# Query square sums of the delta rule: transpose, reduce and a folding product in place of one-column products

## The edit

The squares `sq` (128 x 512) are turned by VectorE in blocks of 32 x 32 into `q_blocks`, and VectorE sums each run of 32 columns into `q_part` (128 x 16). What is left is a sum over four groups of 32 partitions. TensorE does it with a constant `fold` (four unit matrices of 32, one above the other, 128 x 32) as the stationary operand and four columns of `q_part` as the moving one, once for each of the four blocks of 32 output partitions. `fold` moves from the second table of constants to the first, so it is there early.

The order changes as well. On VectorE the transpose stands after `silu2` of the values and ahead of `out_rows(h, 3)`, the reduction between `attention(g)` and `out_base(h)`, and `q_norm(g)` goes from ahead of `v_side(g)` to behind it. On TensorE the sums go from ahead of `v_rows(g)` to the end of the head's fill, directly ahead of `v_new(g, 0)`. ScalarE's squares of the next head wait for the transpose and no longer for the product.

```diff
+    parts["fold"] = np.tile(np.eye(BLK), (NBLK, 1))
...
+        q_blocks, q_part = sb("q_blocks", [P, T]), sb("q_part", [P, T // BLK])
...
             def q_squares(h):
                 act.wait_ge(s["seq_ready"], CONV[f"q{h}"] + 1)
-                act.wait_ge(s["qss_ps"], h) if h else act.wait_ge(s["k_sq"], CH * H)
+                act.wait_ge(s["q_turned"], h) if h else act.wait_ge(s["k_sq"], CH * H)
...
+            def q_turned(g):
+                dve.wait_ge(s["q_sq"], g + 1)
+                if g:
+                    dve.wait_ge(s["q_sums"], g)
+                dve.transpose(q_blocks[:, :], sq[:, :]).then_inc(s["q_turned"], 1)
+
+            def q_sums(g):
+                dve.wait_ge(s["q_turned"], g + 1)
+                if g:
+                    dve.wait_ge(s["qss_ps"], g)
+                dve.tensor_reduce(q_part[:, :], q_blocks[:, :].rearrange("p (b i) -> p b i", i=BLK), AX.X, ALU.add)\
+                    .then_inc(s["q_sums"], 1)
...
             k_sides(0)
             inv_t_64(0)
             base_turned(1)
+            q_turned(0)
             attention(0)
             v_side(0)
+            q_sums(0)
             q_norm(0)
...
                     k_sides(g)
                     silu2(f"v{g}", vT[:, :])
+                    q_turned(g)
                 out_rows(h, 3)
                 if ahead:
                     attention(g)
+                    q_sums(g)
                 out_base(h)
                 if ahead:
+                    v_side(g)
                     q_norm(g)
-                    v_side(g)
...
             def q_sums(g):
-                pe.wait_ge(s["q_sq"], g + 1)
+                pe.wait_ge(s["q_sums"], g + 1)
                 pe.wait_ge(s["l64_ev"], g + 1)
-                for c in range(CH):
-                    mm = pe.matmul(ps[:, 4, 2 * P + c:2 * P + c + 1], chunk(sq, c), K["ones"][:, 0:1], start=True, stop=True)
+                for b in range(NBLK):
+                    mm = pe.matmul(ps[b * BLK:(b + 1) * BLK, 4, 2 * P:2 * P + CH], K["fold"],
+                                   q_part[:, :].rearrange("p (c b) -> p b c", b=NBLK)[:, b], start=True, stop=True)
                 mm.then_inc(s["qss_ps"], 1)
...
             v_rows(0)
+            fill_to(48)
             q_sums(0)
-            fill_to(48)
...
                     qk_products(g)
-                    q_sums(g)
                     fill(F_A)
                     v_rows(g)
                     fill_to(48 * (g + 1))
+                    q_sums(g)
...
-                return pe.matmul(ps[b * BLK:(b + 1) * BLK, 7, 0:3 * KT], K2["fold"],
+                return pe.matmul(ps[b * BLK:(b + 1) * BLK, 7, 0:3 * KT], K["fold"],
```

More of the change, by code:

```diff
@@ L153, in shape_constants_2 @@
     parts["halves"], parts["halves_m"] = np.eye(P)[i ^ 32], np.eye(P)[i ^ 16]
-    parts["fold"] = np.tile(np.eye(BLK), (NBLK, 1))
     for name, width in (("freq", 64), ("freq_m", 32)):
@@ L368, in build @@
             l32_ps l32_ev l32_r l32_inv l32_t l64_ps l64_ev l64_r l64_t kn_ps kside ks_ps rhs_ready qk_ps attn_ready
-            dmin q_sq qss_ps q_norm vn_ps vb_ready v_ps v_ev st_ps st_ready o_ps o1_ps o1_ev o_ready
+            dmin q_sq q_turned q_sums qss_ps q_norm vn_ps vb_ready v_ps v_ev st_ps st_ready o_ps o1_ps o1_ev o_ready
             o_sq o_base o_pow o_scaled o_tr g_f g_hi g_lo res
```

## What the kernel has to compute

```python
def l2_normalize(t):
    return t * lax.rsqrt(jnp.sum(t * t, axis=-1, keepdims=True) + RMS_EPS)

q = l2_normalize(q.reshape(B, S, DN_HEADS, DN_HEAD_DIM))
k = l2_normalize(k.reshape(B, S, DN_HEADS, DN_HEAD_DIM))
...
o = chunk_gated_delta_rule(q, k, v, beta, g)
o = o * lax.rsqrt(jnp.mean(o * o, axis=-1, keepdims=True) + RMS_EPS) * norm_w * silu(z)
```

## Baseline

| what | value |
|---|---|
| time, median of 3 runs | 1075.32 us (1075.08 to 1077.98) |
| profiled execution | 1078.42 us, span 1076.6 us |
| TensorE busy | 1051.5 us (98%) |
| VectorE busy | 615.9 us (57%) |
| ScalarE busy | 473.7 us (44%) |
| granted TensorE clock, mean | 0.996 |
| stretch 209 to 230 us, one head of the recurrence: TensorE, VectorE, ScalarE busy | 21.00, 14.97, 12.86 of 21.00 us |

### Profiler output for the unedited kernel

One profiled execution on the slowest core, in us unless ns is written; L12 is line 12 of the kernel. 1 busy time (PEld: TensorE's weight loads), 2 busy tenths in 40 slices (PEclk: granted clock), 3 DMA queues, 4 the chain that ended last, 5 costly groups with the idle time before them and its releaser, 6 DMA issues. The chain is left out here.

```text
span 1076.6 us, 16197 instructions
## 1 busy us (share of the span) xinstructions
PE 1051.5 (98%) x5603; PEld 868.5 (81%) x5603; DVE 615.9 (57%) x1367; ACT 473.7 (44%) x1057; POOL 484.5 (45%) x276
## 2 busy tenths in 40 slices
PE   7999999999999999999999999999999999999997
PEld 6887888888888888888888888887788887776775
DVE  6776847767747535522122124737966767655677
ACT  6654346655643431431332233343334444445444
POOL 5786412332336775774675476446222122113230
PEclk9999999999999999999999999999999999999999
DMA  6554441222116254443441634604214011100021
GB/s 213 148 140 111 117 111 51 69 60 60 40 31 196 75 176 137 118 157 116 138 156 54 199 112 143 171 20 108 69 30 99 21 40 50 30 20 21 20 70 79
DMA packets 168438, 101.61 MB, mean 94 GB/s; under 512 B 30936, under 2 KB 161324, under 8 KB 167340
## 3 DMA queue, kind: packets, MB, share of 16 engines
q1 hardware_dynamic: 168204, 100.59, 32.2%
q10 hardware_dynamic: 160, 0.07, 0.0%
HBM read 95.64 MB, written 3.16 MB: 92 GB/s over the span
## 5 line engine op out<-in xcount | busy, mean ns | idle before, releaser
L1290 POOL TENSOR_TENSOR wlo<-stage,whi 128x1024 fp32r<-128x1024 f32 (+1 forms) x105 | 274.3, 2617 | 217.3 <-ACT whi L785 209.0
L2314 PE MATMUL ps<-hhi,whi 128*128 128x512 f32 (+1 forms) x728 | 306.5, 421 | 1.1 <-DVE zs L1588 0.5
L2314 PE MATMUL ps<-hhi,wlo 128*128 128x512 f32 (+1 forms) x728 | 296.5, 407 | 0.0
L2314 PE MATMUL ps<-hlo,whi 128*128 128x512 f32 (+1 forms) x728 | 288.4, 400 | 0.0
L2314 PEld LDWEIGHTS ps<-hhi,whi 128*128 128x128 f32 (+1 forms) x728 | 137.0, 188 | 35.2 <-issue 5.1
L1390 POOL TENSOR_TENSOR wlo<-stage,whi 128x1024 fp32r<-128x1024 f32 (+3 forms) x40 | 73.8, 1847 | 197.8 <-ACT whi L1072 197.8
L785 ACT ACTIVATE whi<-stage 128x1024 fp32r<-128x1024 f32 x104 | 109.7, 1056 | 119.7 <-PE ps L2314 87.4
L2314 PEld LDWEIGHTS ps<-hhi,wlo 128*128 128x128 f32 (+1 forms) x728 | 137.2, 188 | 29.6 <-issue 6.3
L2314 PEld LDWEIGHTS ps<-hlo,whi 128*128 128x128 f32 (+1 forms) x728 | 137.0, 188 | 26.2 <-issue 1.9
L2314 PE MATMUL ps<-ahi,whi 128*128 128x512 f32 x312 | 122.2, 392 | 0.8 <-DVE xT L1774 0.8
L1167 ACT ACTIVATE prob<-ps,aneg 128x128 f32<-128x128 f32 (+1 forms) x96 | 50.7, 529 | 163.6 <-DVE aneg L2105 131.4
(11 more groups left out here) (400 smaller groups left out, 1740.8 us busy)
## 6 DMA issues: line engine op xcount, KB each, us to landing
stage<-dn_w_in SPq DMA_DIRECT2D x32, 512.0 KB, 4.3
stage<-mlp_w_up SPq DMA_DIRECT2D x32, 512.0 KB, 4.5
stage<-mlp_w_down SPq DMA_DIRECT2D x32, 512.0 KB, 5.1
mod_w<-ada_w SPq DMA_DIRECT2D x8, 1536.0 KB, 6.7
stage<-w_in SPq DMA_DIRECT2D x17, 512.0 KB, 4.0
gcrow<-gc_rows SPq DMA_DIRECT2D x16, 256.0 KB, 3.6
stage<-dn_w_out SPq DMA_DIRECT2D x8, 512.0 KB, 3.4
stage<-w_in SPq DMA_DIRECT2D x9, 256.0 KB, 2.9
```

The source lines that it names most:

```text
L1290: pool.tensor_tensor(wlo[:, slot, 0:ks, 0:cols], stage[:, slot, 0:ks, 0:cols], whi[:, slot, 0:ks, 0:cols], ALU.subtract).then_inc(s["w_lo" ...
L2314: mm = pe.matmul(bank, w[:, slot, k - ks[0], 0:width], x[:, k], start=(i == 0), stop=(i == len(todo) - 1))
```

## Measured

The edit cost 1.5% of the run time.

The changed kernel takes 1093.01 us (median of 6 runs, 1090.59 to 1094.6) against 1075.68 us for the kernel before: a ratio of 1.0152 over all runs, 95% interval [1.0142, 1.0162] (the two medians alone give 1.0161). It is 17 us slower, three times the loss that was forecast, and above the top of the range.

A forecast was written before the change was run, and what follows sets the result against it. VectorE's chain to the value scaling was taken as the bound: each of seven heads 0.5 to 1.0 us longer, plus about 0.7 us ahead of the first, together 4 to 8, taken as 6: 1081.3 us, range 1077.0 to 1084.5.

The forecast's parts named there:

- The direction: Whole kernel: the change makes it slower, chance 0.77; faster 0.10, within 0.3% 0.13.
- the term between the output base and the scaling: VectorE, output base start (230.50) to value scaling (231.18): 0.1 to 0.6 us can go, as the query norm moves behind.
- The new VectorE work on the chain: Transpose and reduction, behind the SiLU of the values and ahead of the scaling: about 0.6 us each, 1.2 us a head.
- No slack on the way to the value scaling: VectorE's chain to the value scaling, needed by the next head's first product, has no more than about 0.1 us slack.
- TensorE's saving: Folding products replacing one-column products on TensorE: about 0.6 us a head, 5 us in all, drowned in the wait.
- Ahead of the first head: Before the first head the reduction stands behind the scaling and the folding products wait for it: another 0.7 us or so.

## Looking back

### Why the prediction was wrong

The direction was right, and the size was not: 1081.3 us (1077.0 to 1084.5) was forecast, 1093.01 us was measured, from 1075.68.

- **Main cause: the output base is held by GpSimd.** The output base (`obase`) adds up four columns from two SBUF tensors on VectorE. While GpSimd splits weights, which reads two SBUF tensors for 2.36 us, it stands still; in the changed kernel it lasts 1.59 us, to 213.99, and GpSimd's operation ends at 213.97. VectorE's order puts the scaling of the values (`vbeta`) behind it, and TensorE's next head behind that. With one of the two inputs moved to PSUM and all else alike the base lasted 0.14 us and the kernel took 1080.18 us: 12.8 of the 17 us. In the profiled executions the stretch from the second head's first product to the last output base is shorter by the same 12.8 us (145.3 and not 158.1): 8.3 of them are the shorter wait (a head of 21.87 and not 23.25 us, in six heads), and 4.5 the lower clock behind that wait, 1.5 us in each of three heads; with the operand moved the clock read 1.00 throughout the heads. How the two share the difference of the medians is not shown. The Trainium skill has this rule (SBUF — State Buffer, section "Who interferes with whom"): a VectorE instruction with two SBUF inputs contends with a GpSimd instruction that reads SBUF, for a port pair that is an exclusive lock. The traces agree: the base ended within 0.03 us of a GpSimd operation's end, before and after the change.
- **The step that failed** is the term between the output base and the scaling. The prediction said that 0.1 to 0.6 of 0.68 us could go there, since the query norm moves behind the scaling and the base may find its sums ready. The sums were ready (ScalarE's last ended at 211.74, the base started at 212.40), yet the stretch grew from 0.68 to 1.51 us. The base's 0.47 us in the kernel before was taken for a wait for its sums, but these had been done at 230.42, ahead of its start at 230.50; it was a hold until GpSimd's shorter operation ended. A row of the same trace told it: ahead of the second head the base lasted 1.78 us, to the end of the long operation. With the operand moved the stretch was 0.07 us, so 0.61 us did go, and 1080.18 us lies in the forecast range.
- **The new VectorE work on the chain** (the transpose and the reduction) took 0.70 and 0.67 us, 0.62 and 0.58 as steps from start to start; 0.6 each was forecast. Right. With the operand moved, and the transpose also put ahead of the SiLU into time in which VectorE waited for ScalarE, the kernel took 1077.63 us, level with the kernel before. The steady head then tells the terms apart: 23.25 us with the change, 21.87 without the hold, 21.37 without the transpose on the chain either, 21.27 before.
- **No slack on the way to the value scaling, so TensorE's saving drowns:** right. The eight rows of the sums fell from 0.95 to 0.25 us, and with the transpose and the reduction left out the kernel took 1076.48 us, no faster than before. One reason was missed: in that kernel TensorE's value rows stood 0.54 us sooner behind the query-key products, and could not come earlier still, for TensorE waited there 0.21 us for the SiLU of the values; the moved products and the query norm took 0.32 and 0.31 us back.
- **Ahead of the first head** 0.7 us more was forecast, for the folding products wait there for the reduction behind the scaling. Counted from the query-key products, the head's first product came after 3.20 us and not after 2.43: 0.77 us more, right. Against the start of the span only 0.28 us of it shows (146.36 against 146.08), because this execution had come to the query-key products 0.49 us sooner (143.16 against 143.65); that place varies, for two kernels with the same order up to there came to the first product at 145.61 and 146.60. From the first head to the second nothing was lost (21.78 and not 22.08 us): there the base had met the long operation before the change as well.
- **A wait costs more than its length.** The sum took TensorE's waits at their length. Behind the wait of 1.86 us the granted clock read 0.54 to 0.56 over 3.7 us in three of six heads of the profiled execution, products followed at 0.42 and not 0.23 us, and each such head was 1.5 us longer. With seven products that nobody reads put into the wait the profiled heads all ran at 1.00, and the stretch up to the last output base was 3.8 us shorter; the median moved by 2.4 us, to 1090.66, with an interval that overlaps that of the changed kernel. The Trainium skill says that TensorE's clock has two states, 1.2 GHz when it has been idle and 2.4 GHz when busy (TensorE: Matmul & The Clock Gate, Part 1). The trace agrees on the two levels, about 0.54 and 1.00 of full clock with steps of 0.42 and 0.23 us.

The account for the profiled executions, to the first product of the last head: 0.28 ahead of the first head, less 0.30 in it, 6 x 1.98 for the next six, and 2 x 1.5 for the clock, together 14.9 us (310.68 against 295.78). One more fall of the clock stands behind it, and the spans differ by 15.8 us (1092.4 against 1076.6).

### What to carry to other kernels

A tiny operation with a long duration in a profile can be a held operation: find what ends when it ends, on every engine, before counting on that time to vanish. An operation with two SBUF inputs on VectorE should not stand ahead of critical work while GpSimd runs long SBUF operations; one input in PSUM freed it here. A step is better measured from an event close ahead of it than from the start of the span: 0.77 us read as 0.28 that way here. Before taking load from TensorE, look which chain releases it next: here ScalarE's tanh, the SiLU and the value scaling ran with 0.1 us of slack, and new VectorE work belonged into the 1.46 us in which VectorE was idle.

### What the runs showed of the hardware

- A 128x4 operation of VectorE lasted 0.14 us with one input in PSUM, and 1.59 us with both in SBUF, inside a GpSimd operation of 2.36 us with two SBUF inputs. Where a GpSimd operation of 1.29 us stood ahead of the long one, back to back (229.65 + 1.29 and 230.90), it ended with the first, at 230.97, and was not held through the second.
- The same wait of 1.86 us was followed by the lower clock (0.54 to 0.56 over 3.7 us) in three heads and not in the three between them (the products behind 239.43 follow at 0.23 us).
- The clock falls in other places too: a fall between 700 and 720 us (0.83 over 10 us) stands in the profiled executions of the kernel before and of the changed one, and not in those with the operand moved alone or with products in the wait. The mean clock of 20 executions of the kernel before lies between 0.993 and 0.999.
- Eight rows of products with a 32-column stationary operand and four moving columns lasted 0.25 us; with 128 stationary columns and one moving column 0.95 us.
